# A fused decoder-layer kernel: expert rows fetched as quarter rows and turned in 32x32 squares on VectorE, with the norm gain multiplied into the rows

## The chip, the cores and the metric

One core of a Trainium2 chip runs the whole kernel. The metric is device time in microseconds (us), the median of some runs. Engines are named as the profile names them: PE is TensorE's matmul side, PEld its weight load, DVE is VectorE, ACT is ScalarE, POOL is GpSimd, and SP is SyncE, which here issues most of the DMA transfers. A q behind a name (SPq, POOLq) is the sequencer of that engine.

## What is computed

One layer of a hybrid decoder for 1024 prompt rows and 64 sample rows, all in float32: a mixer (windowed attention beside a convolution), cross-attention to a memory, and a mixture of experts. The change touches the last part alone:

```
x = x + hier_moe(rmsnorm(x, norm_ffn_g), ...)

def hier_moe(h, w_rg, b_rg, w_re, b_re, w_gate, w_up, w_down):
    lg = t @ w_rg + b_rg                       # 4 groups, the best one is taken
    le = t @ w_re + b_re                       # 8 experts in it, the best two are taken
    comb = softmax of the two * probability of the group
    a = einsum('td,edf->tef', t, w_gate)
    b = einsum('td,edf->tef', t, w_up)         # D = 1024, 32 experts of 256 columns
    act = silu(a) * b * comb
    y = einsum('tef,efd->td', act, w_down)
```

## The kernel before

The rows go through the layer in NT = 9 tiles (one of 64 rows, eight of 128). In the last loop over tiles, VectorE makes the normed rows Z3 of tile s3 (line 2233: row times its 1/rms, without the gain), SP stores them to a scratch tensor in HBM (z_scratch, line 631), PE turns them (line 1323), and VectorE multiplies the gain norm_ffn_g in as it copies the turned tile out of the bank to H3 (line 2284), which the router multiplies with its weights (line 1186). Behind it a ranking of rows by expert runs on PE and VectorE and ends in a TABLE of row numbers by expert and place. From it `place` (lines 1204 and 1205) and lines 2187 to 2190 make the indices of the rows that each block takes, and POOL is let go.

Then comes the expert loop of NB = 24 blocks. A block is 128 places, in four tiles of PART = 32 rows, and each tile belongs to one expert. The order of blocks and the six weight slots (SLOTS) are fixed tables (BLOCKS, COLUMNS, `weight_plan`). For block n:

- POOL fetches its rows with one indirect DMA of 128 rows of 4 KB (`gather`, line 753) into ZG[n % 2]. It waits until PE has turned block n - 2, which used that buffer.
- PE turns the 128x1024 rows in eight 128x128 transposes (`turn_rows`, line 1370) into banks 0 and 1. VectorE copies them out to HG[n % 2] with the gain multiplied in (`take_rows`, line 2406).
- PE multiplies with the gate and up weights (`gate_up`, line 1383, 32 columns of stationary rows for each tile, 32 matmuls in a block, of which the trace records two parts each), ACT applies silu (line 1770) and VectorE the product and the routing share (`activate`, line 2410). PE turns the result (line 1415), ACT copies it out (line 1772), PE multiplies with the down weights (`down`, line 1390), and ACT and VectorE copy the two halves of the output to YB (lines 1777 and 2426).
- POOL adds the 128 output rows to the result in HBM with two indirect DMAs (lines 759 and 761), one for prompt rows and one for sample rows. A row that isn't of the DMA's kind is skipped by its bounds.
- SP loads the weights (lines 469, 470 and 474: gate, up and down, 1 MB each). A slot's gate and up weights are loaded anew when the last gate_up that reads them is done, its down weights when the last down is.

PE works on the blocks overlapped. Step n on PE is written out by hand in this order: gate_up of block n + 1, the transposes of block n's activations, turn_rows of block n + 2, down of block n. On VectorE it is: activate n, take_rows n + 2, copy of the output of n, and in steps 0 to 7 a piece of the plan for rows that overflow their expert's places (`route_rest`). On POOL: gather n + 2, add n - 3. Indirect DMAs all stand in one queue (q0 in the profile) and the loads of SP in another (q1); both run on the same 16 DMA engines.

Weights in HBM are read as 8 KB for each partition: partition p takes rows 8p to 8p + 7 (`expert_rows`). So the turned rows must have column 8p + c of a row at partition p, which the stored rows have by a permutation as they are written (`by_row` in line 2233).

## Time and profile before

| what | value |
|---|---|
| median of 3 runs | 1292.58 us (1292.09 to 1294.19) |
| the profiled execution, its own time | 1293.57 us |
| its span | 1291.8 us |
| PE busy | 1179.8 us, 91% |
| DVE busy | 696.6 us, 54% |
| ACT busy | 323.7 us, 25% |
| POOL busy | 143.1 us, 11% |
| granted PE clock, mean | 0.963 |
| DMA | 194.89 MB in 48914 packets |

The first row is what the change will be measured against. The profile is of one further execution, whose own time is 1.0 us above the median and whose span lacks 1.8 us that lie around it. A busy share is an average over stages with different limits. The expert loop, with which the change deals, runs from about 980 us to the end.

### The profile page before, as it was taken

What the parts mean: (1) busy time and instruction counts of PE and PEld (TensorE: products, weight loads), DVE (VectorE), ACT (ScalarE), POOL (GpSimd) and SP (SyncE); (2) the same over time, 40 slices, a digit from 0 to 9 for tenths busy, and PEclk for the clock granted to TensorE, in tenths of its full rate; (3) what the DMA queues carried; (4) which work ended last, traced back from release to release, by engine and by line L of the source; (5) the groups of instructions that cost most, each with busy time, mean ns of one, the idle gap of its engine ahead of it and who ended that gap; (6) DMA issues with size and microseconds to landing.
All of it is one profiled execution on the core that took longest, in us unless ns stands there. A gap on an engine that the chain in (4) does not pass through costs nothing.

```text
span 1291.8 us, 17640 instructions
## 1 busy us (share of the span) xinstructions
PE 1179.8 (91%) x6451; PEld 603.6 (47%) x6451; DVE 696.6 (54%) x2166; ACT 323.7 (25%) x934; POOL 143.1 (11%) x159
## 2 busy tenths in 40 slices
PE   7989879999999998798999999999777999999895
PEld 3435545545545546454455565556543334333231
DVE  1118689999999998621344454545553264222121
ACT  1133435344344448211112111111100110110100
POOL 0000000000000000200000000000001232333332
PEclk9998899999999998999999999999887999999898
DMA  8871000121001004248110011000558999999993
GB/s 317 303 247 36 1 1 25 71 93 33 33 1 33 25 1 169 98 161 338 33 49 18 33 49 49 33 1 33 234 220 347 398 340 309 336 379 381 391 351 63
DMA packets 48914, 194.89 MB, mean 151 GB/s; under 512 B 12240, under 2 KB 15094, under 8 KB 36515
## 3 DMA queue, kind: packets, MB, share of 16 engines
q1 hardware_dynamic: 37883, 173.79, 35.0%
q0 software_dynamic: 10368, 17.87, 5.8%
q10 hardware_dynamic: 576, 2.10, 0.4%
q8 instruction: 52, 0.85, 0.3%
q14 instruction: 35, 0.29, 0.1%
HBM read 172.60 MB, written 42.36 MB: 166 GB/s over the span
## 4 chain that ended last, share of the span: by engine, by line
PE 48%; DVE 6%; issue 2%; DMA 2%; ACT 0%; POOL 0%; SPq 0%; POOLq 0%; DVEq 0%
PE bank L1383 11%; PE bank L835 9%; PE bank L1329 8%; PE bank L1390 7%; PE bank L1307 3%; PE bank L1267 2%; PE bank L1370 2%; PE bank L1108 1%; DMA W<-in_w_mo 1%; DMA W<-in_cache_mem_k 1%; PE bank L1186 1%; PE bank L1415 1%; DVE G L1825 1%; PE bank L841 1%; PE bank L1283 1%
## 5 line engine op out<-in xcount | busy, mean ns | idle before, releaser
L835 PE MATMUL bank<-W,G 128*128 128x512 f32 (+1 forms) x768 | 314.0, 565 | 3.8 <-DVE G L1825 3.0
L1881 DVE SCALAR_TENSOR_TENSOR W<-W,dwT 128x128 f32<-128x128 f32 (+1 forms) x1048 | 271.9, 338 | 0.0
L835 PEld LDWEIGHTS bank<-W,G 128*128 128x128 f32 x768 | 145.2, 192 | 150.6 <-issue 147.2
L1383 PE MATMUL bank<-W 128*32 128x512 f32 x1344 | 171.7, 596 | 1.4 <-DVE W L2406 1.4
L1329 PE MATMUL bank<-W 128*128 128x512 f32 x256 | 115.2, 598 | 0.2 <-DVE W L2275 0.2
L1108 PE MATMUL bank<-W 128*128 128x512 f32 x256 | 112.7, 598 | 0.0
L708 POOL TENSOR_SCALAR st<-st 128x1 f32<-128x1 f32 (+3 forms) x40 | 7.9, 198 | 893.3 <-DVE st L1979 442.6
L2406 DVE TENSOR_TENSOR W<-bank,cvec 128x512 f32<-128x512 f32 x48 | 30.9, 687 | 133.4 <-PE bank L1370 133.4
L1383 PEld LDWEIGHTS bank<-W 128*32 128x32 f32 x1344 | 49.1, 111 | 106.5 <-issue 104.5
L1390 PE MATMUL bank<-W 128*32 128x512 f32 x672 | 87.3, 595 | 1.0 <-ACT W L1772 0.9
L1108 PEld LDWEIGHTS bank<-W 128*128 128x128 f32 x256 | 48.5, 192 | 58.6 <-issue 58.4
L1329 PEld LDWEIGHTS bank<-W 128*128 128x128 f32 x256 | 46.7, 190 | 51.6 <-issue 51.5
L1772 ACT ACTIVATE W<-bank 128x256 f32<-128x256 f32 x24 | 9.2, 385 | 196.4 <-PE bank L1415 196.4
L1383 PE MATMUL bank<-G,W 128*32 128x512 f32 x192 | 51.0, 622 | 5.4 <-issue 5.4
L1818 DVE TENSOR_SCALAR G<-G,st 128x1024 f32<-128x1024 f32 (+1 forms) x20 | 15.1, 753 | 67.3 <-POOL st L712 58.3
L753 POOL DMA_INDIRECT W<-z_scratch,idx_i x24 | 25.5, 1062 | 187.0 <-PE bank L1370 169.2
L1390 PEld LDWEIGHTS bank<-W 128*32 128x32 f32 x672 | 22.1, 109 | 44.1 <-issue 42.6
L1579 ACT ACTIVATE W<-W,st 128x256 f32<-128x256 f32 (+2 forms) x68 | 32.5, 479 | 40.4 <-DVE st L1946 40.4
L2426 DVE COPY W<-bank 128x512 f32<-128x512 f32 x16 | 11.1, 692 | 56.2 <-PE bank L1390 56.2
L830 PE MATMUL bank<-cst,G 128*128 128x128 f32 (+1 forms) x160 | 23.3, 294 | 16.4 <-issue 5.9
L1307 PE MATMUL bank<-W,G 128*128 128x128 f32 x256 | 32.3, 287 | 4.2 <-DVE W L2269 4.2
L1604 ACT ACTIVATE W<-W,st 128x256 f32<-128x256 f32 (+2 forms) x68 | 27.0, 479 | 33.2 <-DVE st L1973 33.2
(358 smaller groups left out, 1528.0 us busy)
## 6 DMA issues: line engine op xcount, KB each, us to landing
W<-in_w_exp_gate SPq DMA_DIRECT2D x27, 1024.0 KB, 12.2
W<-in_w_exp_up SPq DMA_DIRECT2D x27, 1024.0 KB, 14.7
W<-in_w_exp_down SPq DMA_DIRECT2D x27, 1024.0 KB, 18.2
W<-in_cache_mem_k SPq DMA_DIRECT2D x8, 1024.0 KB, 5.4
W<-in_cache_mem_v SPq DMA_DIRECT2D x8, 1024.0 KB, 7.8
W<-in_w_in SPq DMA_DIRECT2D x4, 1792.0 KB, 26.3
G<-in_w_exp_gate SPq DMA_DIRECT2D x5, 1024.0 KB, 14.4
G<-in_w_exp_up SPq DMA_DIRECT2D x5, 1024.0 KB, 17.3
```

Of the source, the lines that this page charges most:

```text
L835: mm = pe.matmul(bank[0:rows, at:at + hi - lo], HT[:, c, 0:rows], w[:, c, lo:hi], start=(c == 0), stop=(c == DC - 1))
L1108: mm = pe.matmul(B[half][0:n3, :], lhs, w_out[:, c, 512 * half:512 * half + 512], start=(c == 0), stop=(c == 7))
L1267: mm = pe.matmul(B[2 + h // 2][0:n2, 256 * (h % 2):256 * (h % 2) + 256], QT2[:, 2 * h + dc, :], MKT[:, 2 * h + dc, :], start=(dc == 0), st ...
L1307: mm = pe.matmul(B[6 + c // 4][:, (c % 4) * 128:(c % 4) * 128 + 128], MV[:, mt, c * 128:(c + 1) * 128], PT2[:, mt, c // 2, :], start=(mt = ...
L1329: mm = pe.matmul(B[2 + half][0:n2, :], OT2[:, c, 0:n2], w_mo[:, c, 512 * half:512 * half + 512], start=(c == 0), stop=(c == DC - 1))
L1370: mm = pe.transpose(B[half][:, c * 128:(c + 1) * 128], ZG[u][:, k * 128:(k + 1) * 128], ident)
L1383: mm = pe.matmul(B[2 + par][lo:hi, :], HG[par][:, c, lo:hi], WGU[u][:, :, c, :], start=(c == 0), stop=(c == DC - 1), skip_group_check=True)
L1390: mm = pe.matmul(B[6 + half][lo:hi, :], AT[par][:, c, lo:hi], WD[u][:, c, 512 * half:512 * half + 512], start=(c == 0), stop=(c == 1), ski ...
L1579: act.activation(sh, sh, ACT.Exp, bias=st[:, 50 + h:51 + h], scale=SCALE, accum_out=st[:, 58 + h:59 + h]).then_inc(M["s_exp"], 2 if s2 == ...
L1604: a = act.activation(sh, sh, ACT.Copy, scale=st[:, 82 + h:83 + h])
L1881: dve.scalar_tensor_tensor(y, src, w, y, ALU.mult, ALU.add).then_inc(M["conv_tap"], 1)
L2406: dve.tensor_tensor(buf[:, 4 * half:4 * half + 4, :], B[half][:, :].rearrange("p (c t) -> p c t", c=4), gain(V_FFN + 4 * half, 4), ALU.mul ...
```

## The change

It replaces the way in which a block's rows come to HG:

- Z3 is now written in its natural order with the gain multiplied in (`scalar_tensor_tensor` with GB, a copy of norm_ffn_g on all partitions, which SP loads once with a 512 KB DMA). H3 becomes a plain copy, and the router's weights are read in the natural order.
- A block's rows are fetched by four indirect DMAs in place of one (`gather_block`). Each takes 128 pieces of 1 KB: DMA q fetches the four quarters of the 32 rows of tile q, quarter s to partitions 32s to 32s + 31.
- The indices for this (seg_i, 4 times the row number plus the quarter) come from 28 small matmuls (`place_segments`) and two VectorE instructions. Blocks 0 and 1 are let go ahead of the old `place` instead of behind it.
- VectorE turns the rows itself, in squares of 32 (`turn_segments`: four transposes of 128x256, straight from ZG to HG). PE has no turn_rows in the loop any more, and VectorE no take_rows. They remain for overflow blocks, in a branch.
- POOL's gather of block n + 2 now waits for VectorE's turn of block n. SP's load of slot 5 waits until all eight DMAs of blocks 0 and 1 have landed.

```diff
-        HG = [view(W, ROUT + 2048 + 1024 * r, DC, 128) for r in range(2)]
+        HG = [view(W, ROUT + 2048 + 1024 * r, 4, DC, 32) for r in range(2)]
...
+            z3_segments = z3_d.rearrange("t (s f) -> (t s) f", s=4)
+
+            def gather_block(n):
+
+                for q, col in enumerate(quarters_of(n)):
+                    pool.indirect_dma_start(out=ZG[n % 2][:, 256 * q:256 * q + 256], out_offset=None, in_=z3_segments,
+                                            in_offset=bass.IndirectOffsetOnAxis(ap=seg_i[:, col:col + 1], axis=0),
+                                            bounds_check=4 * NTOK - 1, oob_is_err=False).then_inc(zg_in[n % 2], 16)
...
                 if n + 2 < NB:
-                    pool.wait_ge(M["zt4_done"], 2 * n + 2)
-                    at = BLOCKS[n + 2]
-                    gather(idx_i[:, at:at + 1], zg_in[n % 2], ZG[n % 2])
+                    pool.wait_ge(M["hg_ready"], n + 1)
+                    gather_block(n + 2)
...
                 if u == 5:
...
-                    sp.wait_ge(zg_in[0], 16)
-                    sp.wait_ge(zg_in[1], 16)
+                    sp.wait_ge(zg_in[0], 64)
+                    sp.wait_ge(zg_in[1], 64)
...
+            place_segments(B[4], 0, 2)
+            place_segments(B[0], 2, QMAX)
             place(B[3], 0)
...
                 if n + 1 < NB:
-                    pe.wait_ge(M["hg_ready"], n * 2 + 4)
+                    pe.wait_ge(M["hg_ready"], n + 2)
...
                 mm.then_inc(M["at_done"], 1)
-                if n + 2 < NB:
-
-                    for mm in turn_rows(n, p, zg_in[p], (n // 2 + 2) * 16):
-                        mm.then_inc(M["zt4_done"], 1)
...
-                    dve.tensor_scalar(by_row(Z3[0:n3, :], DC), XB(s3)[0:n3, :].rearrange("p (f c) -> p f c", c=DC), st[0:n3, 41:42], None, ALU.mult).then_inc(M["z3_ready"], 1)
+                    if s3 == 0:
+                        dve.wait_ge(M["gb_in"], AFTER["gb_in"] + 16)
+                    dve.scalar_tensor_tensor(Z3[0:n3, :], XB(s3)[0:n3, :], st[0:n3, 41:42], GB[0:n3, :], ALU.mult, ALU.mult).then_inc(M["z3_ready"], 1)
...
-                        dve.tensor_tensor(H3[:, 4 * half:4 * half + 4, 0:n3], src, gain(V_FFN + 4 * half, 4, n3), ALU.mult).then_inc(M["h3_ready"], 1)
+                        dve.tensor_copy(H3[:, 4 * half:4 * half + 4, 0:n3], src).then_inc(M["h3_ready"], 1)
...
+            def turn_segments(n):
+
+                dve.wait_ge(zg_in[n % 2], 64 * (n // 2 + 1))
+                for q in range(4):
+                    a = dve.transpose(HG[n % 2][:, q], ZG[n % 2][:, 256 * q:256 * q + 256].rearrange("p (f c) -> p c f", c=DC))
+                a.then_inc(M["hg_ready"], 1)
...
                 if n + 2 < NB:
-                    take_rows(None, HG[p], M["zt4_done"], n * 2 + 5, M["hg_ready"])
+                    turn_segments(n + 2)
```

How this moves instructions stands in three places. First PE, one step in the middle of the loop, before (L1383 is gate_up, L1415 turns the activations, L1370 is turn_rows, L1390 is down):

```order
L1383 MATMUL bank<-W 32x512 [waits wgu_in3,ab_ready,wgu_in4,hg_ready]
L1383 MATMUL bank<-W 32x512 x31
L1415 MATMUL bank<-cst,W 128x128 [waits ab_ready]
L1415 MATMUL bank<-cst,W 128x128
L1370 MATMUL bank<-cst,W 128x128 [waits zg_in1]
L1370 MATMUL bank<-cst,W 128x128 x7
L1390 MATMUL bank<-W 32x512 [waits wdn_in0,yb_readyD,wdn_in1,yb_readyA,at_ready]
L1390 MATMUL bank<-W 32x512
```

The same on PE with the change (L1412, L1444 and L1419 are gate_up, the activations' turn and down):

```order
L1412 MATMUL bank<-W 32x512 [waits wgu_in0,ab_ready,wgu_in3,hg_ready]
L1412 MATMUL bank<-W 32x512 x31
L1444 MATMUL bank<-cst,W 128x128 [waits ab_ready]
L1444 MATMUL bank<-cst,W 128x128
L1419 MATMUL bank<-W 32x512 [waits wdn_in0,yb_readyD,wmk_in3,yb_readyA,at_ready]
L1419 MATMUL bank<-W 32x512 x15
```

The eight transposes are gone, and down, which waits for ACT's copy (at_ready), follows the two short transposes directly.

Second POOL in the middle of the loop, before (one gather, two adds in a step):

```order
L753 DMA W<-z_scratch,idx_i 128x1024 [waits zt4_done]
L759 DMA out_y_p<-W,idx_i 1024x1024 [waits added1,yb_readyD,yb_readyA]
L761 DMA out_y_s<-W,samp_i 64x1024
L753 DMA W<-z_scratch,idx_i 128x1024 [waits zt4_done]
L759 DMA out_y_p<-W,idx_i 1024x1024 [waits added2,yb_readyD,yb_readyA]
```

And POOL with the change (four gathers, two adds in a step):

```order
L776 DMA W<-z_scratch,WR 128x256 [waits hg_ready]
L776 DMA W<-z_scratch,WR 128x256 x3
L782 DMA out_y_p<-W,idx_i 1024x1024 [waits yb_readyD,yb_readyA]
L784 DMA out_y_s<-W,samp_i 64x1024
L776 DMA W<-z_scratch,WR 128x256 [waits hg_ready]
```

A step issues six indirect DMAs where it issued three, in the same place.

Third VectorE in the middle of the loop, before (activate, the two copies of turned rows, the copy of the output):

```order
L2410 SCALAR_TENSOR_TENSOR W<-bank,dwT,W 128x128x2 [waits at_done,gu_exp]
L2406 TENSOR_TENSOR W<-bank,cvec 128x512 [waits zt4_done] x2
L2426 COPY W<-bank 128x512 [waits dn_done,added0]
L2410 SCALAR_TENSOR_TENSOR W<-bank,dwT,W 128x128x2 [waits at_done,gu_exp]
L2406 TENSOR_TENSOR W<-bank,cvec 128x512 [waits zt4_done] x2
```

And VectorE with the change:

```order
L2443 SCALAR_TENSOR_TENSOR W<-bank,dwT,W 128x128x2 [waits at_done,gu_exp]
L2430 STREAM_TRANSPOSE W<-W 128x256 [waits zg_in0]
L2430 STREAM_TRANSPOSE W<-W 128x256 x3
L2459 COPY W<-bank 128x512 [waits dn_done,added0]
L2443 SCALAR_TENSOR_TENSOR W<-bank,dwT,W 128x128x2 [waits at_done,gu_exp]
```

VectorE itself now waits for the fetched rows (zg_in), ahead of its copy of the block's output.

## Rows read from the trace of the kernel before

**Rows 1.** The page, part 2: busy tenths of the DMA engines in 40 slices.

```profile
DMA  8871000121001004248110011000558999999993
```

**Rows 2.** The chain of waits in order of time, expert loop: start us, us, what.

```profile
1110.17 0.87 PE bank L1370 x8
...
1121.85 0.87 PE bank L1370 x8
...
1196.45 5.38 issue
1201.83 8.79 PE bank L1383 x64
```

**Rows 3.** Timeline of PE, one step in mid-loop and one near the end: start, us.

```profile
1156.45 0.44 PE L1415 MATMUL bank<-cst,W 128*128 128x128 f32 x2
1156.73 1.04 PE L1370 MATMUL bank<-cst,W 128*128 128x128 f32 x8
1157.69 3.64 PE L1390 MATMUL bank<-W 128*32 128x512 f32 x32
...
1268.96 0.44 PE L1415 MATMUL bank<-cst,W 128*128 128x128 f32 x2
1269.87 0.62 PE L1390 MATMUL bank<-W 128*32 128x512 f32 x2 [0.47 <-ACT W L1772]
```

**Rows 4.** One stretch: busy PE, PEld, DVE, ACT, POOL, then PEclk, DMA share, GB/s.

```profile
1052.00:1064.00 12.00, 11.95 (x112) 4.09 (x106) 8.06 (x32) 1.26 (x3) 4.39 (x4) 1.00 0.88 284
```

**Rows 5.** DMA queues from 1139.5 to 1142.5 us: packets, MB, share of 16 engines.

```profile
q1 hardware_dynamic: 128, 0.93, 73.1%
q0 software_dynamic: 125, 0.35, 29.2%
```

**Rows 6.** DMA queues from 1112 to 1240 us: packets, MB, share of 16 engines.

```profile
q1 hardware_dynamic: 5676, 41.32, 77.7%
q0 software_dynamic: 4328, 7.81, 24.4%
```

**Rows 7.** The page, part 3: the queue of indirect DMAs over the whole span.

```profile
q0 software_dynamic: 10368, 17.87, 5.8%
```

**Rows 8.** Timeline of POOL, the first gather and a step in mid-loop.

```profile
974.60 1.27 POOL L753 DMA_INDIRECT W<-z_scratch,idx_i  x1 [17.40 <-DVE idx_i L2188]
...
1146.90 1.07 POOL L753 DMA_INDIRECT W<-z_scratch,idx_i  x1 [6.87 <-PE bank L1370]
1148.28 1.58 POOL L759 DMA_INDIRECT out_y_p<-G,idx_i  x1 [0.31 <-issue]
```

**Rows 9.** DMA issues from 1112 to 1250 us: count, KB, median us to landing.

```profile
W<-in_w_exp_gate SPq DMA_DIRECT2D x11, 1024.0 KB, 20.9
...
W<-z_scratch,idx_i POOLq DMA_INDIRECT x11, 8.7
```

**Rows 10.** Line L753 from 974 to 977 us, the first two gathers.

```profile
DMA to landing us min/median/max: 4.7/4.9/5.1
```

**Rows 11.** The chain of waits at the loop's start: gate_up of blocks 0 and 1.

```profile
981.79 7.89 PE bank L1383 x64
...
991.64 7.07 PE bank L1383 x64
```

**Rows 12.** Line L474 from 1239 to 1242 us, the last two loads of down weights.

```profile
L474 SPq DMA_DIRECT2D W<-in_w_exp_down x2: 338/338/338, 1239.6 to 1240.7; - x2
...
DMA to landing us min/median/max: 26.7/27.4/28.1
```

**Rows 13.** VectorE's groups by form: busy us, mean ns, then idle before.

```profile
L2410 DVE SCALAR_TENSOR_TENSOR W<-bank,dwT,W 128x256 f32<-128x256 f32 x24 | 16.4, 681 | 0.1
L2233 DVE TENSOR_SCALAR W<-G,st 128x1024 f32<-128x1024 f32 x8 | 10.7, 1337 | 2.8 <-POOL st L712 2.8
L2265 DVE TENSOR_TENSOR W<-W,st 128x1024 f32<-128x1024 f32 x8 | 9.8, 1224 | 0.3
...
L2111 DVE TENSOR_SCALAR W<-W,LG 128x256 f32<-128x256 f32 x8 | 2.8, 354 | 0.3
```

More of the change, by code:

```diff
@@ L57 @@
 HALVES = [k for k, b in enumerate(COLUMNS) if len(b) == 2 and b[1][3] == 2]
-assert BLOCKS[0] == 0 and [c[2:4] for c in COLUMNS[0]] == [(0, 2), (0, 2)]
+assert [c[2:4] for c in COLUMNS[BLOCKS[0]]] == [(0, 2), (0, 2)]
+QMAX = max(max(c) for c in CAPS)
 QUARTER = [[k for k, b in enumerate(COLUMNS) if len(b) == 2 and b[1][2:4] == (q, 1)] for q in range(5)]
@@ L265, in rc @@
             return RC[:, lo:lo + CAT[name][1] - CAT[name][0]]
-        tri, sel, caps, ones, iota, tri33, tok, thr, o16 = (rc(n) for n in ("tri", "sel", "caps", "ones", "iota", "tri33", "tok", "thr", "o16"))
+        tri, sel, caps, ones, iota, seg, tri33, tok, thr, o16 = (rc(n) for n in ("tri", "sel", "caps", "ones", "iota", "seg", "tri33", "tok", "thr", "o16"))
         LG3 = view(LG, 0, NT, 36)
@@ L478, in by_row, with quarters_of @@
             return rows.rearrange("p (c f) -> p f c", c=c)
+        def quarters_of(n):
+            return [(q0 + k) * NE + rank_of(g, j) for g, j, q0, count in COLUMNS[BLOCKS[n]] for k in range(count)]
         def spread_pt(mt, b):
@@ L1352, in _, with place_segments @@
                     expert_numbers()
+            def place_segments(bank, q0, q1):
+                for q in range(q0, q1):
+                    for s in range(4):
+                        mm = pe.matmul(bank[PART * s:PART * s + PART, NE * q:NE * q + NE], TABLE[0:2 * NE, PART * q:PART * q + PART], PERM[0:2 * NE, :], start=True, stop=True, skip_group_check=True)
+                mm.then_inc(M["r_cols"], 1)
             pe.wait_ge(M["r_tt"], AFTER["r_tt"] + 1)
+            place_segments(B[4], 0, 2)
+            place_segments(B[0], 2, QMAX)
             place(B[3], 0)
@@ L1376, in tiles_of, with gate_up @@
                 return [(PART * k, PART * k + PART, u) for k, u in enumerate(slots)]
-            def gate_up(tiles, par, upper=0):
+            def gate_up(tiles, par):
                 for c in range(DC):
-                    if c == DC // 2 and upper:
-                        pe.wait_ge(M["hg_ready"], upper)
                     for lo, hi, u in tiles:
-                        mm = pe.matmul(B[2 + par][lo:hi, :], HG[par][:, c, lo:hi], WGU[u][:, :, c, :], start=(c == 0), stop=(c == DC - 1), skip_group_check=True)
+                        mm = pe.matmul(B[2 + par][lo:hi, :], HG[par][:, lo // PART, c, :], WGU[u][:, :, c, :], start=(c == 0), stop=(c == DC - 1), skip_group_check=True)
                 return mm
@@ L1454, in _ @@
                 with pe.Fori(1, OVER + 1) as n:
-                    for mm in turn_rows(0, 0, zg_in[0], n * 16 + 16 * EVEN):
+                    for mm in turn_rows(n):
                         mm.then_inc(M["over_t"], 1)
@@ L1458, in _ @@
                     pe.wait_ge(wgu_in[0], n * 32 + 32 * LOADS[0])
-                    gate_up([(0, 128, 0)], 0).then_inc(M["over_gu"], 1)
+                    gate_up([(PART * k, PART * k + PART, 0) for k in range(4)], 0).then_inc(M["over_gu"], 1)
                     pe.wait_ge(M["ab_ready"], n + NB)
@@ L2427, in expert_step @@
                 route_rest(n)
[L2429 to L2430 removed]
+            turn_segments(0)
+            turn_segments(1)
             for n in range(NB):
```

65 lines of the change are left out of this document (35 added, 30 removed).

## The prediction

> **What bounds the kernel now.** I read the page first, for the stage: the DMA engines are idle for most of the span and full in its last quarter [rows 1], which is the expert loop. So that stage has two candidates, PE and the DMA engines, and the average over the span tells nothing of it. Then the chain of waits for that stage. It stays on PE from block to block with a period of 1121.85 - 1110.17 = 11.68 us [rows 2], and breaks once, at 1196.45, where PE waits 5.38 us for what the chain has no releaser for, by the loads below its weights, and then runs a gate_up in 8.79 instead of some 6.9 us: 7.3 us in all. The stretches and queues tell why: from 1112 to 1240 us the two queues keep the engines busy for 77.7 + 24.4 = 102% of the time [rows 6], a load of weights takes 20.9 us from issue to landing [rows 9], and even the last two loads, issued at 1239.6 and 1240.7, land 27 to 28 us later, the second at 1268.8 [rows 12]. PE's last down, one short step behind the one at 1269.87 [rows 3], starts about 1275.5. In the middle of the loop there are gaps (0.88 from 1052 to 1064 us [rows 4]). So the loop runs at PE's pace, with the DMA engines full for about 5 blocks at its start (990 to 1050) and for 12 from 1112 on, where they are within 7 us of setting the end.
>
> **What the change takes from PE.** The row transposes start 0.28 us behind the activations' turn, and down starts 0.96 us behind them: 1157.69 - 1156.45 = 1.24 us from L1415 to L1390 [rows 3]. Near the end of the loop, where no block is left to turn, the same two lines stand 1269.87 - 1268.96 = 0.91 us apart, and what ends the wait is ACT's copy of the turned activations [rows 3]. The eight transposes are thus mostly cover for that copy. Taking them out saves 1.24 - 0.91 = 0.33 or 0.34 us for each of 22 blocks, **-7.5 us**, not 22 x 0.96 = 21. The new period is 11.34 us.
>
> **What it adds to the DMA queues.** The queue of indirect DMAs has 10368 packets in all [rows 7], 432 for each block; with three DMAs in a block that is 144 each, 9 on each of 16 engines. While both queues have work, their packets take turns: 125 of q0 beside 128 of q1 in 3 us [rows 5], though those of q1 are twice as large. A turn of q1 costs 0.777 x 128 x 16 / 5676 = 0.280 us, one of q0 0.244 x 128 x 16 / 4328 = 0.116 us [rows 6]. A block's 27 packets of q0 therefore need 27 x (0.280 + 0.116) = 10.7 us when loads are waiting, just under 11.68. The gathers keep up, with 8.7 us to landing against 4.7 in an empty queue [rows 9, 10].
>
> With the change a block issues six DMAs, 54 packets on an engine. The bytes are the same, so I leave q0's own time at 27 x 0.116 = 3.1 us, and add the turns: 54 x 0.280 + 3.1 = **18.2 us a block**, 6.9 over the period of 11.34. The 1 KB packet is not in a row. Its bounds: a quarter of the present cost (as taken), and as much as the mean packet now (54 x 0.116 = 6.3 of own time, 21.4 us a block). I take the first, since the 8 KB packets of q1 cost 2.4 times those of q0, so cost follows bytes more than count. The Trainium skill, "DMA: Bandwidth & Descriptors", Specifications, puts the smallest transfer at line rate at 512 B; by it the first bound holds.
>
> **How much of it reaches PE.** The double buffer swallows some. A gather of block k + 2 goes out when block k is turned, two periods (22.7 us) before it is wanted, and VectorE's turn may then be some 7 us late until gate_up of k + 2 stands on PE (one period from the end of down, less copy, activate of 0.68 [rows 13] and turn). That allows 29 us. Without a backlog the four gathers need about 4 + 36 x 0.280 = 14 us. So 15 us of lateness are free, at 6.9 a block 2.2 blocks; from then on each block takes 18.2 us while loads are waiting. VectorE waits ahead of its copy of the output and of the next activate, so both of those are late as well, and through them the down and the next turn of activations on PE.
>
> While a block pays, the loads' queue drains: 54 turns are 6 loads (9 packets each: 5676 packets for 41.32 MB), against 4 that a block issues. In the long stretch the backlog is 20.9 us [rows 9] at 128 / 39.4 = 3.25 us a load, 6.4 loads, gone after 3 paying blocks; then q1 is empty part of the time, the gathers catch up and PE runs at its own pace, until the last blocks, where I add half a block. In the short stretch of 5 blocks 2.2 are swallowed and at most 2.8 pay; I take 1.5, the middle. Five paying blocks, 5 x 6.9 = **+34.5 us**. With blocks late, PE no longer runs ahead of its weights: the wait and slow gate_up of 7.3 us at 1196 go, **-7.3 us**.
>
> **The loop's start.** POOL was let go by `place` and starts at 974.60 [rows 8]; eight small matmuls and one VectorE instruction take the place of two matmuls and two casts, so the same. It issues four gathers for block 0, a gather and the gap behind it being 1.07 + 0.31 = 1.38 us [rows 8]: the last goes out 4.1 us later and lands at 974.6 + 4.1 + 4.7 [rows 10] = 983.4. The turn on VectorE isn't in the trace. Its four 128x256 instructions cost between 4 x 0.354 and 4 x 0.681 us [rows 13], 1.4 to 2.7 (below that nothing excludes a little). gate_up of block 0 starts near 985.3 instead of 981.79 [rows 11]. Between the first two gate_ups 1.96 us were lost (991.64 - 981.79 - 7.89), which the new order mostly keeps free. Block 1 starts near 993.6: **+2.0 us**. SP's load of slot 5 goes out some 6 us later; block 2 needs it, a period later, so it costs nothing unless block 1's gathers take over 15 us.
>
> **The rest, at nothing.** Z3: a two-tensor instruction of 128x1024 costs 1.22 against the strided 1.34 [rows 13], -0.1 for each of 9 tiles. H3's copy reads the same bank. The gain's 512 KB load stands behind the last loads of w_mo, and the first Z3 needs two matmul chains after those; without that cover it costs what one such transfer lasts, under 2 us. The 20 matmuls of the second group push `place` back by about 2 us, which only the adds' indices and the gates wait for. POOL's six issues take 4 x 1.38 + 2 x 1.89 = 9.3 us of 11.34. VectorE loses two copies and gains the 1.4 to 2.7 us above, and in its fullest stretch it was busy 8.06 of 12 us [rows 4]. Overflow code isn't run.
>
> **Sum.** -7.5 + 34.5 - 7.3 + 2.0 = +21.7 on the profiled 1293.6 (span 1291.8 and 1.8 around it), which is 1.0 above the median: 1292.6 + 21.7 = **1314.3 us**.
>
> **Rivals.**
> 1. Faster: the turns are taken not by packet but by DMA or by bytes, so quarter rows wait no longer than whole ones. For it: in rows 5 a DMA of q0 and one of q1 have 9 packets each, so the rows can't tell turns of one packet from turns of a few. Against it: turns by bytes would have given q0 two packets for one. Then the edit of PE counts alone, until the weights bind: the last land at 1268.8, 7 us ahead of PE's last down, and stay where they are. With the same stall at 1196 as now, the gain is 7.5 - 2.0 at most, and 3 where the weights hold it: 1287 to 1290 us. It decides if the lateness never passes 15 us. The Trainium skill, "DMA: Bandwidth & Descriptors", Queues, rings and completion order, says that an engine drains a packet of some 9 to 17 descriptors from one ring before it switches; if a gather's nine went in one turn against single weight descriptors, this rival would be the outcome, and rows 5 would show far more of q0 than of q1.
> 2. No change: lateness stays under 29 us because POOL, which waits for earlier adds and for the turn of block k, never puts so much in the queue; the weights then end the loop where they do now. 1291 to 1295 us.
> 3. Much slower: a 1 KB packet costs like a whole row's. 21.4 us a block, 10 over, with 6 to 8 paying blocks, since own time also slows the loads: 1292.6 - 12.8 + 60 to 80 = 1340 to 1360 us.
> 4. PE keeps its transposes in the loop, or VectorE's turn costs far more than 2.7 us. The listing of instructions excludes the first. The second needs over 6 us a turn to matter.
>
> **How the numbers follow.** Forecast 0.67, rival 1 0.15, rival 2 0.08, rival 3 0.09, rival 4 0.01. My count of five paying blocks is the weakest number; two to eight give 1293.6 to 1335. The range takes these, most of rivals 1 and 2, and leaves rival 3 out: 1289 to 1336. A measurement of this kernel tells 0.2% (2.6 us) from nothing. Faster gets rival 1, 0.15; same gets rival 2, 0.08, with 0.01 of the forecast; slower the rest, 0.76.
>
> **What would show it.** In the profile after: L1444 to L1419 0.91 us apart; gathers landing over 20 us after issue in the stretches where the DMA share is 1; the queues' counts still one to one there; PE and VectorE waiting on the DMA of z_scratch for several us at a time, about five blocks of 18 us; the weights' time to landing shorter than now; no wait for weights near 1196. It is wrong if gathers land in 10 to 15 us throughout, or if q0 has many more packets than q1 in such a stretch.

## The result and the profile after

The changed kernel takes 1302.68 us (median of 11 runs) against 1294.36 us for the kernel before (11 runs), a ratio of 1.007 with a 95% interval of 1.005 to 1.009: 8.3 us slower by the medians, 9 by the ratio. The three runs behind the 1292.58 of the table above are among the 11. The forecast was 21.7 us slower. The direction held and the value lay in the range, but the step that made most of the sum, 34.5 us for five paying blocks, did not happen, and another loss stood in its place.

The page after, first PE's and the DMA engines' busy tenths, then the two queues of the loop (packets, MB, share of 16 engines), then the gathers' group and two of VectorE's:

```profile
PE   7989879999999998797999999999767989989895
...
DMA  8860000210000004258111011000757999999992
...
q1 hardware_dynamic: 37883, 174.31, 34.6%
q0 software_dynamic: 11520, 17.88, 5.8%
...
L776 POOL DMA_INDIRECT W<-z_scratch,WR x96 | 98.7, 1028 | 121.3 <-DVE W L2430 75.2
...
L2459 DVE COPY W<-bank 128x512 f32<-128x512 f32 x16 | 11.1, 691 | 134.1 <-remote 69.7
...
L2430 DVE STREAM_TRANSPOSE W<-W 128x256 f32<-128x256 f32 x96 | 53.4, 614 | 3.6 <-issue 3.6
```

q0 has 11520 packets. The forecast's 54 on each engine in a block would have been 20736 [rows 7]. A block now has 480, 48 more than before, and since the two adds are as they were, a gather of quarter rows has 48 packets where a whole one had 144. Its 128 pieces of 1 KB travel in 32 packets of 4 KB, beside 16 small ones. A stretch at the loop's start in which q1 is nearly idle shows it:

```profile
DMA packets 250, 0.71 MB, mean 130 GB/s; under 512 B 104, under 2 KB 104, under 8 KB 219
...
q0 software_dynamic: 203, 0.46, 30.2%
q1 hardware_dynamic: 47, 0.25, 11.2%
```

This is 977.5 to 983 us. As many packets are under 2 KB as under 512 B, so there is none of 1 KB. x_half below, with two gathers a block, has 9216 packets, 96 fewer in a block: 48 for a gather again.

PE, mid-loop, in the timeline (start us, us, what):

```profile
1107.19 0.44 PE L1444 MATMUL bank<-cst,W 128*128 128x128 f32 x2
1108.10 3.64 PE L1419 MATMUL bank<-W 128*32 128x512 f32 x32 [0.47 <-issue]
...
1118.54 0.44 PE L1444 MATMUL bank<-cst,W 128*128 128x128 f32 x2
1119.45 3.64 PE L1419 MATMUL bank<-W 128*32 128x512 f32 x32 [0.47 <-issue]
```

From the activations' turn to down it is 0.91 us, and from down to down 11.35, as forecast from [rows 2, 3]. The chain of waits at the loop's start, which answers to [rows 11]:

```profile
985.42 8.29 PE bank L1412 x52
993.70 0.44 issue
994.14 1.30 PE bank L1412 x3
995.44 0.12 issue
995.56 1.31 PE bank L1412 x4
996.87 0.12 issue
996.99 1.30 PE bank L1412 x4
998.28 0.12 issue
998.40 7.47 PE bank L1412 x65
```

These are gate_up of blocks 0 and 1 in one piece, 128 matmuls. From about 992 to 998.4 PE issues three or four in 1.4 us, where four take 0.43 us otherwise. There is no semaphore wait in a gate_up, and the clock isn't the reason: the stretch has a granted clock of 1.00. Columns are as in [rows 4]:

```profile
992.00:998.40 6.40, 5.62 (x20) 0.86 (x15) 0.00 (x0) 0.00 (x0) 3.99 (x4) 1.00 1.01 417
```

What POOL does then are four gathers, the thirteenth to the sixteenth in a row; the ninth to the twelfth stood beside the same gate_up, from 986.35 on, and lengthened nothing. I call such matmuls **stretched**. In the loop a gate_up has 6.46 us from its first matmul's start to its last one's. In the profile before none of 21 that stand clear of waits and of the slow clock is over 6.48. After, five of 21 are clearly over it (6.62 to 7.47) and four by a little (6.49 to 6.55), 2.8 us in all.

Executions differ by some us in what runs ahead of the loop, so I count from the last store of z_scratch (958.58 before, 960.50 after). From there to the end of the span it was 333.2 us and is 343.3, 10.1 more: +1.7 to the start of the first gate_up, +3.2 from there to the first down (18.1 before, 21.3 after), +2.6 from the first down to the 23rd (270.0 and 272.6), and +2.5 behind it. PE saves 7.3 us in the loop, so 9.9 us of other losses stand against it there. One is in the first of these lines of the chain; the others answer to the break in [rows 2]:

```profile
1137.60 19.39 DMA W<-in_w_exp_down
...
1206.53 4.66 issue
1211.18 4.45 PE bank L1412 x17
```

down of block 12 waits 3.6 us for weights, and at 1206 there is the wait that the kernel before has at 1196, with the slow clock behind it; wait and slow gate_up are 7.5 us together, where they were 7.3. Weights still end the loop's second half at some places, as they did. The largest of the other losses is in block 4, where PE waits 2.7 us for VectorE's activations and then runs a down in 5.34 us in place of 3.64, at the slow clock: from the gate_up ahead of these to the next it is 15.8 us, 4.5 over the period, against 12.9, 1.2 over it, before. With the 2.8 us of stretch and the 3.1 that block 12's wait has over the usual 0.47, these make up most of the 9.9.

### The profile page after: what moved, and what is told of

The parts are those of the page before. It is cut to its first block, busy times and chain, and to the rows that moved or that the text cites. A ratio compares the mean times of both kernels' runs of the same rounds, so it can differ in the third digit from the quotient of the medians.

```text
span 1303.8 us, 17560 instructions
## 1 busy us (share of the span) xinstructions
PE 1173.9 (90%) x6315; PEld 590.2 (45%) x6315; DVE 715.9 (55%) x2214; ACT 323.7 (25%) x934; POOL 217.8 (17%) x231
## 3 DMA queue, kind: packets, MB, share of 16 engines
q0 software_dynamic: 11520, 17.88, 5.8%
## 4 chain that ended last, share of the span: by engine, by line
PE 45%; DVE 5%; issue 4%; DMA 3%; another core or an unknown queue 1%; ACT 1%; POOL 0%; SPq 0%; POOLq 0%; DVEq 0%; ACTq 0%
PE bank L1412 10%; PE bank L857 9%; PE bank L1351 8%; PE bank L1419 6%; PE bank L1329 2%; PE bank L1289 2%; DMA W<-in_w_exp_down 1%; PE bank L1130 1%; DMA W<-in_w_mo 1%; DMA W<-in_cache_mem_k 1%; PE bank L1208 1%; DVE G L1845 1%; PE bank L863 1%; PE bank L1305 1%
## 5 line engine op out<-in xcount | busy, mean ns | idle before, releaser
L1412 PE MATMUL bank<-W 128*32 128x512 f32 x1344 | 179.7, 599 | 4.7 <-issue 4.3
L776 POOL DMA_INDIRECT W<-z_scratch,WR x96 | 98.7, 1028 | 121.3 <-DVE W L2430 75.2
L1412 PEld LDWEIGHTS bank<-W 128*32 128x32 f32 x1344 | 55.5, 111 | 110.4 <-issue 106.4
L1419 PE MATMUL bank<-W 128*32 128x512 f32 x672 | 90.6, 617 | 13.1 <-ACT W L1792 6.6
L2459 DVE COPY W<-bank 128x512 f32<-128x512 f32 x16 | 11.1, 691 | 134.1 <-remote 69.7
L1412 PE MATMUL bank<-G,W 128*32 128x512 f32 x192 | 52.5, 642 | 4.7 <-issue 4.7
L2430 DVE STREAM_TRANSPOSE W<-W 128x256 f32<-128x256 f32 x96 | 53.4, 614 | 3.6 <-issue 3.6
L1419 PEld LDWEIGHTS bank<-W 128*32 128x32 f32 x672 | 22.7, 113 | 60.2 <-issue 50.2
L1599 ACT ACTIVATE W<-W,st 128x256 f32<-128x256 f32 (+2 forms) x68 | 32.5, 479 | 40.4 <-DVE st L1966 40.3
L2459 DVE COPY G<-bank 128x512 f32<-128x512 f32 x8 | 5.5, 692 | 58.4 <-PE bank L1419 42.4
```

The costliest lines, as they stand in the source:

```text
L776: pool.indirect_dma_start(out=ZG[n % 2][:, 256 * q:256 * q + 256], out_offset=None, in_=z3_segments, in_offset=bass.IndirectOffsetOnAxis(a ...
L1412: mm = pe.matmul(B[2 + par][lo:hi, :], HG[par][:, lo // PART, c, :], WGU[u][:, :, c, :], start=(c == 0), stop=(c == DC - 1), skip_group_ch ...
L1419: mm = pe.matmul(B[6 + half][lo:hi, :], AT[par][:, c, lo:hi], WD[u][:, c, 512 * half:512 * half + 512], start=(c == 0), stop=(c == 1), ski ...
L1599: act.activation(sh, sh, ACT.Exp, bias=st[:, 50 + h:51 + h], scale=SCALE, accum_out=st[:, 58 + h:59 + h]).then_inc(M["s_exp"], 2 if s2 == ...
L2430: a = dve.transpose(HG[n % 2][:, q], ZG[n % 2][:, 256 * q:256 * q + 256].rearrange("p (f c) -> p c f", c=DC))
```

## The experiments

"Start" below is the time from the first gate_up to the first down. Ratios are to the kernel before, with the 95% interval. "Stretch" is the sum over the loop's gate_ups, clear of waits and slow clock, of what they have over 6.46 us, in the profile of the run.

| run | edit | ratio | start, us | stretch, us |
| --- | --- | --- | --- | --- |
| before | | 1 | 18.1 | 0.0 |
| after | | 1.007 (1.005 to 1.009) | 21.3 | 2.8 |
| e_slot5 | slot 5 loaded earlier | 1.0074 (1.0054 to 1.0094) | 18.2 | 7.7 |
| e_pe8 | + 8 transposes on PE | 1.0109 (1.0090 to 1.0128) | 22.5 | 12.3 |
| e_peturn | turned by PE | 1.0086 (1.0064 to 1.0108) | 19.6 | 19.7 |
| e_adds_first | adds ahead of gathers | 1.0038 (1.0016 to 1.0060) | 24.4 | 2.2 |
| x_dummy | before + 3 empty gathers | 1.0039 (1.0027 to 1.0052) | 18.1 | 11.1 |
| x_five | before + 2 empty gathers | 1.0019 (1.0005 to 1.0032) | 18.1 | 4.9 |
| x_half | two of four gathers | 0.9937 (0.9921 to 0.9952) | 16.3 | 0.0 |
| x_gap | pause ahead of adds | 1.0019 (1.0002 to 1.0036) | 22.1 | 0.0 |
| x_start | adds first, blocks 2 and 3 held | 1.0019 (1.0004 to 1.0034) | 16.3 | 1.3 |
| x_start2 | adds first, block 3 held | 1.0060 (1.0037 to 1.0082) | 17.0 | 7.9 |
| x_best | row broken everywhere | 1.0025 (1.0010 to 1.0039) | 17.7 | 0.1 |
| x_best_pe8 | x_best + 8 transposes | 1.0024 (1.0009 to 1.0038) | 17.3 | 0.0 |
| x_best_s5 | x_best, slot 5 earliest | 1.0009 (0.9996 to 1.0021) | 16.4 | 0.0 |
| x_best_s5b | x_best, slot 5 earlier | 1.0010 (0.9995 to 1.0026) | 19.2 | 0.0 |
| x_pre | before + gain in the rows | 1.0001 (0.9985 to 1.0016) | 18.0 | 0.0 |
| x_noload | after, no reloads | 0.9954 (0.9937 to 0.9971) | 21.1 | 2.0 |
| x_noload_before | before, no reloads | 0.9928 (0.9911 to 0.9944) | 17.8 | 0.0 |
| x_best_noload | x_best, no reloads | 0.9916 (0.9889 to 0.9943) | 17.4 | 0.0 |

**First round: is it the weights?** The theory from the profile was that the stream of weights ends the loop and starts later, so that PE's saving is swallowed (A), against a loss all through the loop (B).

e_slot5, in SP's loads:

```
                 if u == 5:
...
-                    sp.wait_ge(zg_in[0], 64)
-                    sp.wait_ge(zg_in[1], 64)
+                    sp.wait_ge(M["z3_out"], 16 * NT)
```

> The changed kernel with one wait moved: SP's loads of slot 5 no longer wait until the eight gathers of blocks 0 and 1 have landed, but only for the last store of z_scratch. Theory A (the stream of weights ends the loop, and it starts late because these three loads went out at 989.8 to 993.4 us instead of 982.2 to 983.7, the next ones at 999.8 instead of 990.5): the loads go out by about 966 us, the last down loads are issued some 6 us earlier than 1251.5, the wait for weights near 1206 shrinks, and the ratio to the kernel before falls from 1.007 to 1.000 to 1.003. Theory B (the 30 turns of q0 a block and POOL's longer queue slow the stream all through the loop, not its start): the ratio stays at 1.005 to 1.009. A third way: the loads now stand ahead of the gathers of block 0, gate_up of block 0 starts some us later, and the ratio rises.

1.0074. Nothing was won. The start was shorter, but the first gate_up began 28.3 us behind the last store instead of 24.9, and more gate_ups were stretched.

e_pe8, in PE's step: `for half ... for c ...: pe.transpose(B[half][...], ident, ident)` behind the turn of the activations.

> The changed kernel with eight transposes of 128x128 put back on PE in every step with n + 2 < NB, behind the turn of the activations, reading the identity and written to banks nobody reads. The period of PE goes back from 11.34 to 11.68 us, 22 times 0.33 = 7.3 us of PE work. Theory A (weights end the loop, so PE's saving is swallowed): no change against the changed kernel, 1.006 to 1.009 against the kernel before. Theory B (PE still sets the end, and the loss comes from the start and from waits): the full 7.3 us come on top, 1.012 to 1.014.

1.0109, some 5 us over the changed kernel where A said none and B 7.3. A alone fell. In this profile 17 of 22 gate_ups are stretched, which sent me to them.

e_peturn:

```
+            def turn_pieces(u, count):
+                pe.wait_ge(zg_in[u], count)
...
+                        mm = pe.transpose(B[half][:, c * 128:(c + 1) * 128], ZG[u][:, k * 128:(k + 1) * 128], ident)
...
-                    a = dve.transpose(HG[n % 2][:, q], ZG[n % 2][...])
+                    dve.tensor_copy(..., B[half][:, :])
```

> The changed kernel with its quarter gathers, but turned as in the kernel before: eight PE transposes and two VectorE copies of 128x512 in place of VectorE's four turns (the rows that the experts read are then arranged wrongly, so their outputs differ; the work is the same). This is the DMA and POOL side of the change, with its tables, alone. Theory A: PE's cost hides under the weights, so the same as the changed kernel, 1.005 to 1.009. Theory B: 1.012 to 1.014. If VectorE's turn is what delays things (the output copy 5.3 to 6.2 us behind the start of down instead of 3.8 in half of the blocks), those delays vanish here and the ratio is under 1.005.

1.0086, with 19.7 us of stretch, the most of all. VectorE's turn isn't what does it. The DMA and POOL side alone costs about as much as the whole change.

e_adds_first moves `add_block(n - 3)` ahead of `gather_block(n + 2)` in POOL's loop.

> The changed kernel with POOL's order inside a step turned round: the two adds of block n - 3 go ahead of the four gathers of block n + 2. The adds' rows then leave some 5 to 8 us earlier and the gathers some 2 to 4 us later. Theory A: no effect, 1.005 to 1.009. If the delays of VectorE's output copy come from POOL's row of four gathers and two adds that now fall on the second half of down, they move or vanish, and with them the 1.6 us more that PE waits in block 4 for the activations: 1.004 to 1.006.

1.0038. The order of POOL's issues matters, with every transfer the same. In the loop one gate_up is left stretched (8.56 us), but the start is 3.1 us longer.

**Second round: POOL's row of issues.** In e_peturn the stretch begins 3.9 to 4.7 us into nearly each gate_up, under the two adds behind four gathers. So theory C: a long unbroken row of DMA issues on POOL stretches PE's matmuls. D: the quarter rows' data do it.

x_dummy, in the kernel before:

```
+            def gather_none(k):
+                pool.indirect_dma_start(out=none_to[:, 4 * k:4 * k + 4], out_offset=None, in_=z3_d.rearrange("t (s f) -> (t s) f", f=4),
+                                        in_offset=bass.IndirectOffsetOnAxis(ap=idxs[:, 3:4], axis=0), ...
...
+                    for k in range(3):
+                        gather_none(k)
                     gather(idx_i[:, at:at + 1], zg_in[n % 2], ZG[n % 2])
```

> The kernel before, in which POOL issues three more indirect gathers ahead of each block's own, with every index out of bounds, so that they move no data: POOL's row of issues is as long as in the changed kernel (four gathers, two adds), its data are as before. So far: theory A (weights end the loop) fell, since earlier loads of slot 5 gave nothing (1.0074) and eight transposes put back on PE cost 4.8 of 7.3 us; the profiles show gate_ups without any wait that last 7.0 to 8.3 us instead of 6.98, in stretches of 0.7 us for a few matmuls, always under POOL's fifth or later issue in a row, and none in the kernel before. Theory C (POOL's long row of issues by itself stretches the matmuls beside it): gate_ups of 7.3 to 8.2 us appear here, and the time rises by 0.5 to 1%. Theory D (the quarter rows' data in the DMA queues do it, not the issues): all gate_ups stay at 6.98 us and the time rises by less than 0.3%.

1.0039, and D falls: the indices are all out of bounds and no row is moved. Each empty gather still has 32 small packets (q0 has 12480 in all, 2112 more for 66 of them), so that it is POOL's row and not these packets is left to x_gap. The timeline of POOL and the chain of this run, the same block:

```profile
1103.57 1.08 POOL L758 DMA_INDIRECT none_to<-z_scratch,idxs  x1 [6.79 <-PE bank L1383]
1104.95 1.04 POOL L758 DMA_INDIRECT none_to<-z_scratch,idxs  x1 [0.31 <-issue]
1106.29 1.00 POOL L758 DMA_INDIRECT none_to<-z_scratch,idxs  x1 [0.30 <-issue]
1107.60 1.00 POOL L763 DMA_INDIRECT W<-z_scratch,idx_i  x1 [0.30 <-issue]
1108.90 1.62 POOL L769 DMA_INDIRECT out_y_p<-W,idx_i  x1 [0.30 <-issue]
1110.83 1.58 POOL L771 DMA_INDIRECT out_y_s<-W,samp_i  x1 [0.30 <-issue]
```

```profile
1094.64 6.87 PE bank L1396 x64
...
1106.32 7.80 PE bank L1396 x64
...
1118.93 7.83 PE bank L1396 x64
```

The gate_up at 1106.32 has the end of POOL's row in its second half and takes 7.80 us in the chain. For the one before it, of 6.87, the row had begun at 1087.92 and its last issue ended 2.3 us into the gate_up. The kernel before has 6.87 here throughout.

x_half, in the changed kernel: `for q, col in list(enumerate(quarters_of(n)))[0:4:2]`, with the counts of the waits halved.

> The changed kernel with two of each block's four gathers left out (half of the rows that the experts read are then stale, so the outputs differ; all other work is the same). POOL's row is two gathers and two adds. Theory C and theory D both: the stretched gate_ups vanish or nearly so. Then the whole of PE's saving should show: a time below the kernel before, 0.992 to 0.998. If neither holds and the loss is elsewhere (VectorE's turn, the tables, the late start), it stays above 1.003.

0.9937. With rows of two gathers and two adds no gate_up is stretched, and 8.2 us are won. That is near the 7.5 of the forecast's first term, but not that term alone: the break at 1196 is gone in this profile, and several downs wait some 1.05 us where 0.47 is usual. The other two gathers of a block thus cost 17 us in the changed kernel. This run has fewer packets too, so it doesn't say how much of that is POOL's row.

x_start puts `if n < 2: pool.wait_ge(M["gu_done"], n + 1)` ahead of the gathers of blocks 2 and 3, with the adds first.

> The changed kernel with the adds ahead of the gathers (which measured 1.0038), and the gathers of blocks 2 and 3 held back until gate_up of block 0 and of block 1 are done, so that POOL's row of sixteen gathers at the loop's start is broken. From the start of gate_up(0) to that of down(0) it was 18.1 us before, 21.3 in the changed kernel, 24.4 with the adds first. Theory C: the stretched matmuls there vanish, 18 to 19 us, and the whole comes to 0.998 to 1.001. The other way: blocks 2 and 3 come late and PE waits as long as was won, 1.003 to 1.005.

1.0019, between the two cases. The start was 16.3 us, so holding the gathers back mends it, but PE then waited 2.0 us for block 2's rows and 2.5 us ahead of the down behind it, as the second case said.

x_noload, the changed kernel without the reloads of weights (`for w in FREED...` left out):

> The changed kernel without the 26 reloads of weight slots inside the loop (later blocks use stale weights, so the outputs differ; all other work is the same). PE never waits for weights, and q1 is empty from about 1000 us on. If the matmuls are stretched only where the loads' traffic and POOL's row meet (in the profiles every stretch begins with q1 full), no gate_up is over 7.0 us here. If POOL's row alone does it, 7.3 to 8.2 us gate_ups remain. The waits for weights of the kernel before, 5.4 us at 1196 and 3.9 at 1084, go as well: 0.985 to 0.99.

0.9954 (0.9937 to 0.9971), less of a gain than the 0.985 to 0.99 expected. The start is 21.1 us, and two gate_ups of 7.5 us remain in the loop. One of them in the chain, and a later gate_up that has the fifth and sixth issue in its first 4 us:

```profile
1067.33 7.89 PE bank L1403 x64
...
1106.56 6.87 PE bank L1403 x64
```

So full load queues aren't needed for a stretch, but they seem to bear on it: of 19 gate_ups with a fifth or later issue beside them for over 1 us only these two are stretched, where in e_pe8, with the loads, 16 of 18 are. The two have the sixth issue in their last third.

**Third round: breaking the row.** x_start2 has the adds first and holds block 3's gathers alone, until block 1's gate_up is done: `if n == 1: pool.wait_ge(M["gu_done"], 2)` ahead of them.

> The changed kernel with the adds ahead of the gathers, and only the gathers of block 3 held back until gate_up of block 1 is done (in the run before, which measured 1.0019, those of block 2 were held back too: that mended gate_up(0) to down(0), 16.3 us against 24.4 with the adds first, but block 2 then came 3.5 us late). Theory C (POOL's row of issues stretches PE's matmuls from about its 13th gather on here): the stretch of gate_up(0) and (1) stays away, block 2 is in time, and the whole comes to 0.997 to 1.000, so this should be the best version that keeps the four gathers. If the row of twelve gathers is itself long enough to stretch them: 1.002 to 1.004.

1.0060, not the 0.997 to 1.000 expected. Block 3's gathers, held back, ran together with block 4's and the first adds, and the gate_up beside that row took 12.7 us. A row that is moved isn't a row that is broken.

x_gap:

```
                 if n >= 3:
+                    if n + 2 < NB:
+                        for k in range(8):
+                            pool.wait_ge(rested, 8 * (n - 3) + k)
+                            pool.memset(rest[:, :], 0.0).then_inc(rested, 1)
                     add_block(n - 3)
```

> The changed kernel, in whose loop POOL does eight small memsets in a chain (1 to 2 us) between a block's four gathers and the two adds behind them. Nothing is moved or left out, the row of issues is only broken there. Theory C, with the length of the unbroken row as the cause: no or far fewer gate_ups over 7.0 us, VectorE's output copy back at 3.8 us behind the start of down, 1.003 to 1.005 (the loop's start keeps its loss). If it is the adds behind gathers whatever lies between, or the sum of issues in a period: the stretches stay, only later, 1.007 to 1.009.

1.0019, 6.6 us better than the changed kernel, by doing more on POOL. The timeline of POOL and the chain beside it:

```profile
1094.28 1.00 POOL L778 DMA_INDIRECT W<-z_scratch,WR  x1 [0.30 <-issue]
1095.28 1.31 POOL L814 MEMSET rest<- 128x16 f32 x8
1097.33 1.63 POOL L784 DMA_INDIRECT out_y_p<-W,idx_i  x1 [0.75 <-issue]
```

```profile
1095.87 6.87 PE bank L1418 x64
...
1107.27 6.87 PE bank L1418 x64
...
1118.62 6.87 PE bank L1418 x64
```

No gate_up in the loop is stretched, with every packet of the changed kernel still there. The adds stand beside gate_up here, to 4.7 us into it at 1107.09, and in e_pe8 adds that ended 4.0 us into gate_up, behind an unbroken row, stretched it by 0.4 to 1.3 us; so it is the break and not only the place. Behind the adds POOL goes on to the next four gathers at once. Such a row, two adds and then four gathers, has its fifth and sixth issue beside a down, here and in e_adds_first, and beside gate_up for under 1 us at most. So no run tells whether the order itself matters or only where the row's end falls.

x_pre takes the gain's part of the change alone (two-tensor Z3, its load, H3's copy) into the kernel before.

> The kernel before with one part of the change alone: the gain multiplied into the rows ahead of the store (the load of the gain, the two-tensor instruction, H3's plain copy, the router's weights in the other order, the wait of slot 4's down load); the experts' rows are then read in another order of features than their weights have, and the gain is multiplied twice, so their outputs differ, with the same work. Every theory so far: no difference, 0.999 to 1.001, as predicted. If this part costs something (the last store of z_scratch stood 1.9 us later in the changed profile than before, though the first did as well): 1.001 to 1.002.

1.0001, as forecast at nothing.

**Fourth and last rounds: what is left.** x_best breaks the row everywhere; `pause(k)` is k memsets as in x_gap:

```
             for n in range(2):
...
+                if n:
+                    pause(8)
                 gather_block(n)
...
                 if n >= 3:
+                    pause(4)
                     add_block(n - 3)
                 if n + 2 < NB:
...
+                    if n < 3:
+                        pause(8)
                     gather_block(n + 2)
```

> The changed kernel with POOL's row broken everywhere: the adds ahead of the gathers, four small memsets ahead of the adds (in time in which POOL waits anyway), and eight memsets (1.3 us, 2.1 us with the gaps) ahead of each of the gathers of blocks 1 to 4. If the row is the cause at the start too: gate_up(0) to down(0) in 17 to 19 us, no gate_up over 7.0 us from there on, and 0.996 to 1.000. If the start's loss has another cause (the loads of slot 5 that begin there, the clock): it stays at 21 to 24 us, and the whole at 1.001 to 1.004, as with the memsets in the loop alone.

The chain at its start, all of gate_up of blocks 0 and 1 in one piece with seven sets at the slow clock:

```profile
979.70 16.88 PE bank L1428 x128
```

That was 20.45 us in the changed kernel (985.42 to 1005.87). So the row is the cause at the start as well, but the whole stayed at 1.0025, outside the 0.996 to 1.000 expected and no better than x_gap, which left the start as it was.

x_five is x_dummy with `range(2)` in place of `range(3)`:

> The kernel before with two instead of three no-data gathers ahead of each block's own: POOL's row is three gathers and two adds. With three the row stretched most gate_ups by 0.2 to 1.2 us (1.0039); with none there was no stretch. If it is the number of issues in a row, and it begins with the fifth: small stretches, 1.000 to 1.002. If it grows with every issue from the first: about two thirds of 0.39%, 1.002 to 1.003. If it takes six: 1.000.

1.0019. Eleven of 21 gate_ups are stretched, by up to 0.55 us. A row of three gathers and two adds is enough, and one issue more brings the sum from 4.9 to 11.1 us. Three others, with the fifth issue at the same place beside them, keep 6.46 us, so the length of the row alone doesn't decide it.

x_best_pe8 is x_best with the eight transposes of e_pe8:

> The version with POOL's row broken everywhere (1.0025), with the eight PE transposes of each step put back as dummies. If the weights end the loop there, PE's 7.3 us hide under its waits: 1.002 to 1.005. If PE ends it: 1.008.

1.0024, the same as x_best. With the stretches gone, 7.3 us of PE work hide.

x_noload_before is the kernel before, and x_best_noload is x_best, with the edit of x_noload:

> The kernel before without the 26 reloads of weight slots (later blocks use stale weights, so the outputs differ). PE's waits for weights go, 7.3 us at 1196 in its profile: 0.993 to 0.995. The changed kernel without reloads measured 0.9954, so this says what the change is worth where no weights are waited for: by theory C it loses there too, by the stretches at the start and in blocks 4 to 6.

0.9928 (0.9911 to 0.9944).

> The version with POOL's row broken everywhere, without the reloads. No weights to wait for and no stretches: if that is all there is, PE's saving shows whole, 7 to 8 us under the kernel before without reloads, 0.987 to 0.989. If the four gathers cost something else, it stays near 0.993 to 0.995.

0.9916 (0.9889 to 0.9943). Without reloads the changed kernel loses 3.4 us to the kernel before, and with the row broken the medians stand 0.9 us the other way. I had expected 7 to 8. The profiles have 2.5, counted from the last store: from the first down to the 23rd 5.0 us less (257.7 against 262.7), where PE's saving is 7.3, and 2.4 us more to the start of the first gate_up. Most of the difference of 2.3 is in one step, block 4's, of 14.66 us against 12.94: PE waits 1.7 us for VectorE, which has a piece of the overflow plan beside its turn, and then the clock is the slow one for 3.4 us, which the other profile doesn't have there.

x_best_s5 has e_slot5's edit in x_best; x_best_s5b lets the loads of slot 5 wait for `zg_in[0]` alone, block 0's gathers, in place of both blocks':

> The version with POOL's row broken everywhere (1.0025), with the loads of slot 5 waiting for the last store of z_scratch alone and not for the gathers of blocks 0 and 1. If the late start of the stream is what is left of the loss: 0.998 to 1.000. If these loads only push block 0's gathers back, as in the first such run where gate_up(0) began 28.3 us behind the last store and not 24.9: 1.002 to 1.004.

1.0009 (0.9996 to 1.0021).

> The same, with the loads of slot 5 waiting for the gathers of block 0 only. gate_up(0) starts as before, and the loads go out some 7 us earlier. If the late start of the stream is what is left: 0.997 to 1.000, the better of the two. If the stream was the limit all along: 1.002 to 1.003.

1.0010 (0.9995 to 1.0026). Both are 2 us better than x_best, within the intervals, and can't be told from the kernel before. The late start of the weights may have been a part of what was left, as theory A had it; these two runs don't show it. No version that does all the work beats the kernel before.

## Why the prediction was right or wrong

**What bounds it**: right that there are two bounds close together, PE and the weights. In x_best PE's work can be raised by 7.3 us and the time stays within its interval.

**What the change takes from PE**: right. 0.91 us, a period of 11.35 in place of 11.68, 7.3 us for 22 blocks. No run gives it whole in the time: without reloads and stretches, 5.0 us of it are left from the first down to the 23rd.

**What it adds to the queues**: this is the step that failed. I counted a packet for each 1 KB piece, 54 on an engine in a block. It was 12 for the gathers and 18 for the adds, 30. With the forecast's own prices that is 30 x 0.280 + 3.1 = 11.5 us against a period of 11.35: some 0.2 us a block, far inside the 15 us that the forecast held free, so no block pays. VectorE stood idle ahead of a turn once, 3.6 us for block 1, and never later. The +34.5 us were not there, and neither rival had this reason. Rival 1 had the turns change; from 1131 to 1134 us 143 packets of q0 stand beside 149 of q1, one to one as before. What changed was the number of packets. The Trainium skill, "DMA: Bandwidth & Descriptors", SWDGE vs HWDGE vs iDMA, says that a packet of the software queue is preferably at most 4096 B and holds up to 64 descriptors. By it a gather of 128 pieces of 1 KB is 32 packets, and the runs agree (11520). Had I used that in place of the nearest row, the queue's term would have been next to nothing.

**The wait at 1196 goes, -7.3**: wrong, as it hung on late blocks. After, it is at 1206. It did go in x_dummy, where the stretches made PE late enough: 11.1 us of stretch there cost 5 us.

**The start, +2.0**: gate_up of block 0 was to begin 3.5 us later (985.3 for 981.79) and begins 1.7 later, 24.9 us behind the last store; that it stands at 985.42 in the profile is luck, as all of the layer ahead ran 1.9 us later there. The part from it to the first down was to be 1.96 us shorter and was 3.2 longer, for the stretch at 992 to 998.4.

**The rest at nothing**: right for the gain (x_pre). VectorE's turn takes 4 x 0.614 us by the group, in the bounds that were 1.4 to 2.7. "POOL's six issues take 9.3 of 11.34 us" was read as room enough. It was the row itself that cost: two more issues than in x_half, where it is harmless, and from the thirteenth on at the start. This cost is missing from the sum, beside the queue's term that was too large. No row of the kernel before could price that, as its rows have three issues; a doubled gather there would have.

**Rivals**: rival 1 gave 1287 to 1290. In effect it was near the truth, since gathers made nobody wait in the loop, though for another reason; the time came out 13 to 16 us above it. Of these, breaking the row gives back 6, and an earlier slot 5 perhaps 2 more. In x_best's profile two waits of 3.7 and 5.8 us ahead of gate_ups, neither of which is in x_best_noload, hold most of the rest. So that the time lay in the stated range, and above the kernel before, is luck: no late gather made a loss, and most of what could be given back came from POOL's row.

## What to carry to other kernels

Count an indirect DMA's packets by its bytes as well as by its rows; the queue's count on the profile's page tells which. An issue on POOL isn't free for PE, even if POOL is idle half the time: keep such rows short or broken, see what PE does beside their end, and look for matmuls that lengthen where nothing is waited for. And where two bounds lie within some us, price a saving with the other bound taken away, as x_noload_before and x_best_noload do.

## What the runs showed of the hardware

- PE's matmuls of 32 columns, four of them side by side, can be stretched while POOL issues the fifth and later of an unbroken row of indirect DMAs. A gate_up then mostly takes 7.3 to 8 us in the chain in place of 6.87, with all indices out of bounds too, at a granted clock of 1.00. With the load queue empty it was 2 of 19 such gate_ups, with loads 5 of 15 in the changed kernel and 17 of 19 in x_dummy. The place counts too: most that have the sixth issue in their last third are stretched. At the loop's start it took the thirteenth issue. The Trainium skill, "SBUF — State Buffer", Who interferes with whom, says that PE never waits on anyone there, and that only VectorE and GpSimd share a port. x_dummy and x_gap speak against the first of these for this case; the measurement decides. What the two engines meet at isn't shown by any run.
- Where such a row lay beside a down, its matmuls kept their pace in the records, but VectorE's copy of the output began up to 6.2 us behind the start of down in the changed kernel, where it is 3.78 in the kernel before. For nearly all from 5.3 us on the profile calls what it waited for "remote":

```profile
1113.41 0.69 DVE L2459 COPY G<-bank 128x512 f32<-128x512 f32 x1 [8.05 <-remote]
...
1125.53 0.69 DVE L2459 COPY W<-bank 128x512 f32<-128x512 f32 x1 [8.77 <-remote]
```

  These stand behind the downs of 1108.10 and 1119.45. In x_gap all are under 4.1 us, and none is called remote. So the end of such a down seems to be late too, by up to 2.4 us. In e_adds_first the copy is on time, at 3.78, where the fifth and sixth issue begin 0.5 and 1.8 us into down, and 4.4 to 4.6 in the two downs where they begin 1.3 to 2.8 us into it: this too goes by the place. It costs only where VectorE has other work behind it, as in block 4, where PE waits 2.7 us for the activations.
- Eight memsets, with which 2.05 us lie between the last gather's issue and the first add's in place of 0.3, are worth 6.6 us in x_gap. Whether the length of the row, the number of its packets, its place beside PE's work or the load on the DMA queues sets the stretch is open.
